# Encoder step with experts: five weight buffers, TensorE in the final sum, rows on VectorE, packed gains, and four unread products

**Profiler page.** One profiled execution on the slowest core, in us unless ns is written; L12 is line 12 of the kernel. 1 busy time (PEld: TensorE's weight loads), 2 busy tenths in 40 slices (PEclk: granted clock), 3 DMA queues, 4 the chain that ended last, 5 costly groups with the idle time before them and its releaser, 6 DMA issues.

```text
span 1308.1 us, 15452 instructions
## 1 busy us (share of the span) xinstructions
PE 1118.4 (85%) x6068; PEld 679.5 (52%) x6068; DVE 418.6 (32%) x907; ACT 285.7 (22%) x584; POOL 211.8 (16%) x227
## 2 busy tenths in 40 slices
PE   4999999997878788899899998899976988887760
PEld 3544555543766677666444556744443544454430
DVE  2001233232646656444442101333442311111115
ACT  2000366643323233120110001322311110111101
POOL 1000254420000101000010000001242322222214
PEclk9999899999789899899899998999997988999995
DMA  9211113011121122410073721054377999999956
GB/s 267 60 43 46 47 65 134 19 58 64 32 104 65 64 81 74 145 54 1 15 266 136 246 90 64 11 189 188 114 309 264 412 416 414 415 414 414 388 202 241
DMA packets 86203, 216.81 MB, mean 166 GB/s; under 512 B 21043, under 2 KB 30131, under 8 KB 77310
## 3 DMA queue, kind: packets, MB, share of 16 engines
q1 hardware_dynamic: 78340, 197.43, 40.5%
q0 software_dynamic: 7760, 18.37, 3.7%
q10 hardware_dynamic: 42, 0.17, 0.1%
HBM read 202.40 MB, written 21.40 MB: 171 GB/s over the span
## 4 chain that ended last, share of the span: by engine, by line
PE 55%; issue 18%; DMA 16%; DVE 5%; POOL 2%; ACT 2%; SPq 2%; POOLq 0%; DVEq 0%; ACTq 0%
PE bank L421 18%; PE bank L417 15%; DMA sb_conv<-w_up 13%; PE bank L2260 4%; PE bank L1082 3%; PE bank L2275 2%; DMA h_rows<-sb_conv 1%; PE bank L1622 1%; PE bank L1692 1%; POOL sb_conv L2140 1%; PE bank L727 1%; PE bank L1087 1%; PE bank L1595 1%; PE bank L747 1%; DMA sb_act_a<-h_rows,sb_attn 1%
## 5 line engine op out<-in xcount | busy, mean ns | idle before, releaser
L421 PE MATMUL bank<-sb_W,sb_act_a 128*128 128x512 f32 x480 | 218.8, 602 | 1.8 <-issue 1.1
L417 PE MATMUL bank<-sb_act_a,sb_W 128*128 128x512 f32 (+1 forms) x768 | 214.2, 437 | 1.3 <-DVE sb_act_a L349 1.3
L417 PEld LDWEIGHTS bank<-sb_act_a,sb_W 128*128 128x128 f32 x768 | 116.4, 192 | 93.6 <-issue 91.7
L421 PEld LDWEIGHTS bank<-sb_W,sb_act_a 128*128 128x128 f32 x480 | 88.3, 192 | 100.5 <-issue 99.4
L2260 PE MATMUL bank<-sb_W,sb_act_b 128*64 128x256 f32 x512 | 70.8, 438 | 19.0 <-DMA sb_W<-w_up 18.1
L1082 PE MATMUL bank<-sb_x 128*128 128x128 f32 x512 | 69.7, 287 | 9.7 <-DVE sb_x L1471 6.2
L1082 PEld LDWEIGHTS bank<-sb_x 128*128 128x128 f32 x512 | 63.1, 198 | 16.5 <-DVE sb_x L1471 6.5
L2260 PEld LDWEIGHTS bank<-sb_W,sb_act_b 128*64 128x64 f32 x512 | 46.8, 158 | 38.7 <-issue 22.7
L2328 DVE TENSOR_TENSOR sb_act_b<-bank,sb_act_b 128x128 f32<-128x128 f32 x34 | 9.9, 291 | 171.6 <-ACT sb_act_b L2309 168.6
L2229 POOL DMA_INDIRECT pair_rows<-sb_act_b,sb_attn x32 | 32.5, 1016 | 193.0 <-DVE sb_act_b L2340 179.2
L2309 ACT ACTIVATE sb_act_b<-bank 128x128 f32<-128x128 f32 x34 | 9.4, 277 | 229.2 <-PE bank L2260 229.2
(11 more groups left out here) (411 smaller groups left out, 1579.6 us busy)
## 6 DMA issues: line engine op xcount, KB each, us to landing
sb_W<-w_gate SPq DMA_DIRECT2D x16, 1024.0 KB, 20.4
sb_W<-w_up SPq DMA_DIRECT2D x16, 1024.0 KB, 25.0
sb_W<-w_down SPq DMA_DIRECT2D x16, 1024.0 KB, 20.2
sb_W<-w_in SPq DMA_DIRECT2D x7, 2048.0 KB, 8.5
sb_conv<-w_gate SPq DMA_DIRECT2D x9, 1024.0 KB
sb_conv<-w_up SPq DMA_DIRECT2D x9, 1024.0 KB
sb_gz<-w_down SPq DMA_DIRECT2D x9, 1024.0 KB, 20.0
sb_act_a<-w_gate SPq DMA_DIRECT2D x9, 1024.0 KB, 20.7
```

What stands on the lines that cost most here:

```text
L417: mm = nc.tensor.matmul(out[:, 0:cols.stop - cols.start], slot(unit)[:, c, m * P:(m + 1) * P], src[:, c, cols], start=c == 0, stop=c == KC ...
L421: mm = nc.tensor.matmul(out[:, :], src[:, c, ja * P:(ja + 1) * P], w, start=c == 0, stop=c == KC - 1)
```

**Starting point.**

| what | value |
|---|---|
| median of three runs | 1303.05 us |
| profiled execution, own time / span | 1309.96 us / 1308.1 us |
| TensorE busy / VectorE / ScalarE / GpSimd, of the span | 85% / 32% / 22% / 16% |
| mean granted TensorE clock | 0.934 |
| 0 to 20 us: TensorE busy, DMA | 5.32 us, 257 GB/s |
| 920 to 940 us: TensorE busy, DMA | 17.59 us, 73 GB/s |
| 980 to 1000 us: TensorE busy, granted clock, DMA | 8.66 us, 0.57, 245 GB/s |
| 1100 to 1200 us: TensorE busy, granted clock, DMA | 84.03 us, 0.91, 415 GB/s |
| 1280 to 1308 us: VectorE busy, DMA | 19.00 us, 256 GB/s |
| 925 to 1000 us: longest waits of TensorE | 9.1 us for the gathered rows (L2251), 4.1 us for ScalarE's L1916 |
| the row product on GpSimd (L2140), its scaling on ScalarE (L330) | 3.92 us, 1.15 us |
| stage of the last tile after its last output product ends at 971.7 | L2140 from 972.56, rows' store issued 979.20, token table 983.1, first gather 988.57 |

**Task.**

```python
h = rmsnorm(x, g_mix)
# h @ w_in -> differential attention heads and gated delta rule heads (short convolution by conv_w)
x = x + mix @ w_out
x = x + cross_attn(rmsnorm(x, g_cross), mem_k, mem_v, w_cq, w_co)
x = x + hier_moe(rmsnorm(x, g_ffn), ...)
y = rmsnorm(x, g_final)

def hier_moe(x, w_grp, b_grp, w_rt, b_rt, w_gate, w_up, w_down):
    grp_prob = softmax(x @ w_grp + b_grp)
    g_top, g_idx = top_k(grp_prob, 1)                    # 1 of 4 groups
    e_logits = (x @ w_rt + b_rt).reshape(N, 4, 8)
    in_grp = take_along_axis(e_logits, g_idx, ...)
    e_top, e_idx = top_k(in_grp, 2)                      # 2 of its 8 experts
    e_w = softmax(e_top) * g_top
    # each token: sum over its two experts of
    #   e_w * (silu(x @ w_gate[e]) * (x @ w_up[e])) @ w_down[e]     1024 -> 256 -> 1024
```

**Patch.** Three further sources of work move, and one buffer is added:

- The gains (four arrays) and the convolution's taps (four) come as one array, by_row, arranged on the host, in one transfer that is issued right after the first tile of x. The first projection is run for the first four tiles' columns before the sample tile is turned.
- The rows for the experts are made by one VectorE operation in place of GpSimd's and ScalarE's. The sample tile is turned and its routing product taken in two halves between the last output product's steps; the counting of the prompt's tokens stands before the last step.
- Five buffers for expert weights in other places; the fifth is loaded in halves: one half in the streams' time, the other and its down weights after the first gather has landed.
- Four 128x512 products of the identity and constants, into a PSUM bank that nobody reads (keep_clock_pe), stand between the routing table and the first turned block.
- In the final sum TensorE adds x and the second result (times a diagonal of w2) in PSUM, and VectorE adds the first; the loads of the results are issued by SyncE instead of GpSimd.

```diff
-SLOTS = 4
+SLOTS = 5
...
-            for m in range(CONV):
-                sp.dma_start(convw[:, :, m], a["conv_w"][0][m].rearrange("(m p) -> p m", p=P),
-                             allow_slow_non_contiguous=True).then_inc(s_small, 16)
...
-            for i, n in enumerate(("g_mix", "g_mem", "g_cross", "g_ffn")):
-                sp.dma_start(gains[:, i, :], a[n][0].rearrange("(c p) -> p c", p=P), allow_slow_non_contiguous=True).then_inc(s_gain, 16)
+            sp.dma_start(x[:, 0, :], a["x_prompt"][0][0:P, :]).then_inc(s_x[0], 16)
+            sp.dma_start(by_row[:, :], a["by_row"][:, :]).then_inc(s_gain, 16)
...
-            for t in range(NT):
+            for t in range(NTP):
                 norm_pe_tile(pe, "mix", t)
+            pe.wait_ge(n_dve["mix"][f"ev{NTP - 1}b"], n_dve["mix"].after(0, f"ev{NTP - 1}b"))
+            run_jobs(pe, ("dq",), act_a, None, [0], range(0, 4))
+            norm_pe_tile(pe, "mix", NTP)
+            run_jobs(pe, ("dq",), act_a, None, [0], range(4, KC))
...
+        def ffn_row_dve(dve, t):
...
+            dve.wait_ge(n_pool["ffn"][f"rn{t}"], n_pool["ffn"].after(0, f"rn{t}"))
...
+            nc.vector.scalar_tensor_tensor(h_row[:, t % 2, :].rearrange("q (c p) -> q c p", c=KC), by_chunk(x[:, t, :]),
+                                           rstd["ffn"][:, t:t + 1], by_chunk(gffn_row), ALU.mult,
+                                           ALU.mult).then_inc(rows_dve.step(f"h{t}"), 1)
...
-        gu_at = [W[:, 0, 0:4096], W[:, 1, 0:4096], conv[:, 0:4096], a_flat[:, 1024:5120]]
+        gu_at = [conv[:, 0:4096], a_flat[:, 1024:5120], W[:, 0, 0:4096], W[:, 1, 0:4096]]
+        gu_halves = [conv[:, 4096:6144], act_b[:, 2816:4864]]
...
             sp.wait_ge(xs_pe["pv"], xs_pe.after(NB - 1, "pv"))
+            for e in range(2, 4):
+                load_gu(e, e, None)
+            for e in range(2):
+                load_down(e, e, None)
+            sp.wait_ge(xs_dve["q"], xs_dve.after(NB - 1, "q"))
+            load_gu(4, 4, None, (1,))
+            sp.wait_ge(s_job, CO_JOBS[-2] + 1)
+            for e in range(2, 4):
+                load_down(e, e, None)
+            sp.wait_ge(s_job, CO_JOBS[-1] + 1)
             for e in range(2):
                 load_gu(e, e, None)
-            sp.wait_ge(s_job, CO_JOBS[-2] + 1)
-            for e in range(2):
-                load_down(e, e, None)
-            sp.wait_ge(s_job, CO_JOBS[-1] + 1)
-            load(2, 2, None)
-            sp.wait_ge(r_pe["lgs"], r_pe.after(0, "lgs"))
-            load(3, 3, None)
+            sp.wait_ge(s_xg[0], 16)
+            load_gu(4, 4, None, (0,))
+            load_down(4, 4, None)
             for e in range(SLOTS, NE):
-                load(e, e % SLOTS, e - SLOTS)
+                load_gu(e, e % SLOTS, e - SLOTS)
+                if e > SLOTS:
+                    load_down(e - 1, (e - 1) % SLOTS, e - 1 - SLOTS)
...
+        def keep_clock_pe(pe):
+            for _ in range(4):
+                nc.tensor.matmul(bank[5][:, :], ident, const[:, 0:512], start=True, stop=True)
...
+        def final_pe(pe):
...
+            def keep(t):
+                for i in range(2):
+                    nc.tensor.matmul(bank[2 * (t % 4) + i][:, :], ident, x[:, t, 512 * i:512 * i + 512], start=True, stop=False)
...
+                pe.wait_ge(s_back[t + NT], 16)
+                for i in range(2):
+                    nc.tensor.matmul(bank[2 * (t % 4) + i][:, :], diag[:, t, :], back[t + NT][:, 512 * i:512 * i + 512],
+                                     start=False, stop=True).then_inc(f_pe.step(f"s{i}"), 1)
...
             route_pe(pe)
+            keep_clock_pe(pe)
             moe_pe(pe)
+            final_pe(pe)
```

More of the change, by code:

```diff
@@ L366, in norm_dve @@
         def norm_dve(dve, k, src, gain, dst):
-            for t in range(NORMS[k] + 1):
-                if t < NORMS[k]:
-                    norm_dve_rows(dve, k, t, src(t))
+            n = NORMS[k]
+            for t in range(n - 1):
+                norm_dve_rows(dve, k, t, src(t))
                 if t >= 1:
                     norm_dve_out(dve, k, t - 1, gain, dst)
+            norm_dve_out(dve, k, n - 2, gain, dst)
+            norm_dve_rows(dve, k, n - 1, src(n - 1))
+            norm_dve_out(dve, k, n - 1, gain, dst)
         def x_tile(t):
@@ L1829, in ffn_turn_pe @@
                 s.arm(pe)
-            n = ORDER.index(("co", t, 1))
+            n = ORDER.index(("co", t, 1 if "b" in half else 0))
             pe.wait_ge(taken(n), taken_count(n))
-            for i, ab in enumerate("ab"):
+            for ab in half:
+                i = "ab".index(ab)
                 if t:
@@ L1881, in first_table, with logits_sample_pe @@
             return mm
-        def route_pe(pe):
[L1884 to L1888, removed]
+        def logits_sample_pe(pe, half):
+            pe.wait_ge(n_dve["ffn"][f"ev{NT - 1}{half}"], n_dve["ffn"].after(0, f"ev{NT - 1}{half}"))
+            pe.wait_ge(taken(CO_JOBS[8]), taken_count(CO_JOBS[8]))
+            for c in range(4) if half == "a" else range(4, KC):
+                mm = nc.tensor.matmul(bank[3][0:64, 0:P], w_route[:, c, :], sample_act[:, c, :], start=c == 0, stop=c == KC - 1)
+            if half == "b":
+                mm.then_inc(r_pe.step("lgs"), 1)
+        def route_pe(pe):
             pe.wait_ge(r_act["lgs"], r_act.after(0, "lgs"))
@@ L2010, in route_prompt_dve, with place_prompt_dve @@
             first_in_dve(dve, slice(0, NTP), NTP).then_inc(r_dve.step("fip"), 1)
+        def place_prompt_dve(dve):
+            dve.wait_ge(r_pe["cump"], r_pe.after(0, "cump"))
+            place_dve(dve, "p", slice(0, NTP), NTP, "b")
         def route_dve(dve):
@@ L2174, in of, with load_gu @@
                 return a[name][0][e] if isinstance(e, int) else a[name][0][bass.ds(e, 1)].rearrange("o r c -> (o r) c")
[L2176 to L2181, removed]
+            def load_gu(e, s, before, halves=(0, 1)):
+                if before is not None:
+                    sp.wait_ge(e_pe["gu"], e_pe.after(before, "gu"))
+                for i in halves if s == 4 else (None,):
+                    for m, name in enumerate(("w_gate", "w_up")):
+                        src = of(name, e).rearrange("(p c) f -> p (c f)", c=KC)
+                        if s == 4:
+                            dst, src = w_gu[s][i][:, m, :, :].rearrange("p c f -> p (c f)"), src[:, D * i:D * i + D]
+                        else:
+                            dst = gu_at[s][:, 2 * D * m:2 * D * m + 2 * D]
+                        sp.dma_start(dst, src).then_inc(s_gu[s], 16)
             def load_down(e, s, before):
@@ L2185, in load_down @@
                     sp.wait_ge(e_pe["d"], e_pe.after(before, "d"))
-                sp.dma_start(w_down[s], of("w_down", e).rearrange("(f p) d -> p f d", p=P)).then_inc(s_down[s], 16)
+                if s == 4:
+                    for f in range(2):
+                        sp.dma_start(w_down[s][f], of("w_down", e)[f * P:f * P + P, :]).then_inc(s_down[s], 16)
+                else:
+                    sp.dma_start(down_at[s].rearrange("p (f d) -> p f d", f=2),
+                                 of("w_down", e).rearrange("(f p) d -> p f d", p=P)).then_inc(s_down[s], 16)
             def load(e, s, before):
@@ L2400, in final_pool @@
                 nc.gpsimd.tensor_tensor(rstd_f[:, c], rstd_f[:, c], C("minus_half")[:, 0:1], ALU.pow).then_inc(f_pool.step("rn"), 1)
+        f_pe = steps("final_pe", "s0 s1")
+        s_landed = sem("pair_rows_landed")
+        def final_pe(pe):
+            f_pe.arm(pe)
+            n = rounds(pe)
+            pe.wait_ge(e_dve["y"], e_dve.after(pe.snap(2 * n + (NE - 1)), "y"))
+            pe.wait_ge(e_act["xt"], e_act.after(pe.snap(2 * n + NE), "xt"))
+            pe.wait_ge(r_dve["dg"], r_dve.after(0, "dg"))
+            def keep(t):
+                for i in range(2):
+                    nc.tensor.matmul(bank[2 * (t % 4) + i][:, :], ident, x[:, t, 512 * i:512 * i + 512], start=True, stop=False)
+            for t in range(NTP):
+                keep(t)
+            for t in range(NT):
+                if t == NTP:
+                    pe.wait_ge(f_dve["x2"], f_dve.after(0, "x2"))
+                    keep(t)
+                pe.wait_ge(s_back[t + NT], 16)
+                for i in range(2):
+                    nc.tensor.matmul(bank[2 * (t % 4) + i][:, :], diag[:, t, :], back[t + NT][:, 512 * i:512 * i + 512],
+                                     start=False, stop=True).then_inc(f_pe.step(f"s{i}"), 1)
         def final_dve(dve):
@@ L2407, in final_dve @@
                 if u < NT:
-                    for k, w in ((0, w1), (1, w2)):
-                        dve.wait_ge(s_back[u + NT * k], 16)
-                        nc.vector.scalar_tensor_tensor(x[:, u, :], back[u + NT * k], w[:, u:u + 1], x[:, u, :], ALU.mult, ALU.add).then_inc(f_dve.step(f"x{k + 1}"), 1)
-                        dve.wait_ge(f_dve[f"x{k + 1}"], f_dve.after(u, f"x{k + 1}"))
+                    dve.wait_ge(s_back[u], 16)
```

(35 more changed lines are left out.)

127 lines of the change are left out of this document (68 added, 59 removed).

**Predicted.** The prediction took the expert stage as bound by weight DMA at 414 GB/s. Savings of 7 us at the start, 17 us from routing and fifth buffer, and 5 us at the end summed to 29 us: 1274 us, range 1263 to 1286.

**Outcome.** The kernel now needs 1.7% less time.

| | before | after |
|---|---|---|
| median | 1303.07 us (4 runs, 1301.93 to 1303.59) | 1280.05 us (4 runs, 1277.26 to 1283.73) |
| ratio of after to before, 95% interval | | 0.9826 (0.98 to 0.9852) |
| the same pair measured again | 1303.12 us (17 runs, 1299.63 to 1308.72) | 1276.31 us (6 runs, 1273.36 to 1280.08), 0.9798 (0.9774 to 0.9822) |
| profiled execution, own time / span | 1309.96 / 1308.1 us | 1277.26 / 1275.4 us |
| TensorE busy, mean granted clock | 1118.4 us, 0.934 | 1131.2 us, 0.955 |

So the two spans stand 32.7 us apart where the medians stand 23.0 apart, and the traces have to be compared stage by stage.

The account below looks back on a forecast made before the run.

Parts of the forecast that it names:

- 7 us at the start: Kernel start: one packed gains transfer and four tiles before the projections, instead of five, save about 7 us.
- 17 us from the routing and the fifth buffer: Routing and expert stream: with the earlier start too, the weight stream ends 17 us sooner.
- 5 us at the end: Final sum: TensorE takes 1.3 us per tile off VectorE, then 12.7 us of loads bound it; about 5 us.
- TensorE's chain passes all of this on: Start: the projections' earlier start, about 7 us, is passed on in full along TensorE's chain.
- The routing: 7 to 9 us: Routing: the wait for ScalarE goes, the last rows are stored sooner; together 7 to 9 us.
- at most 1 us for the unread products: Before the first gather: four products fall in idle time and TensorE still waits after them; at most 1 us.
- TensorE's 4.1 us wait for ScalarE: Routing: TensorE's wait for ScalarE, itself behind GpSimd's row product, goes; 4.1 us.
- The last rows were stored: After the last output product: one 1.3 us VectorE operation lets the last rows be stored 3 us sooner.
- The forecast's way to a slower kernel: Routing: delayed table and colliding preloads make the first gather 15 us later, ending at 1308 us; slower had chance 0.03.
- The fifth buffer: 8.4 us forecast: Expert stage: one expert less in the stream bound by the queues saves 8.4 us.
- divided 250.9 us by 30 experts: Expert stream: 34 experts less the four already loaded leave 30 streamed in 250.9 us, 8.4 us each.
- hidden behind the first product: Fifth buffer: a third is filled before the routing; the rest follows the first gather, hidden behind the first product.

**Why the prediction was about right in time, and where its terms missed.**

The forecast was 1274 us with 1263 to 1286 us as range, by a sum of 7 us at the start, 17 us from the routing and the fifth buffer, and 5 us at the end. The kernel measured 1280.05 us, and 1276.31 us when the pair was measured again (before: 1303.07 and 1303.12 us).

**The main cause.** Five parts, each of which shortens its own stage of one chain, make nearly the whole gain: the packed gains, the rows made on VectorE, the four unread products before the first expert, the fifth weight buffer, and the final sum on TensorE. With all five undone at once and only the changed orders of work left, the kernel took 1301.24 us beside 1301.45 us of before (ratio 0.9996, 0.9977 to 1.0016). In the profiled executions the start went from 128.2 to 124.1 us, the stage of the rows and the routing from 144.8 to 137.8 us, the first expert's product from 5.88 to 3.67 us, the weight stream behind it from 250.9 to 243.9 us, and the tail from 57.6 to 53.7 us. That is 4.1 + 7.0 + 2.2 + 7.0 + 3.9 = 24.2 us; with the second profile of the changed kernel it is 5.3 + 6.8 + 2.2 + 7.3 + 5.8 = 27.4 us. The two measurements by time say 23.0 and 26.8 us. In the stream's 7.0 us are 2.6 us that stay when the five parts are undone; they come from a new order of the weight loads. No single part carries it: undone alone, measured against the second measurement of the changed kernel, they cost 3.6 us (unread products), 8.6 us (fifth buffer), 6.3 us (final sum), 3.7 us (packed gains) and 5.6 us (rows on VectorE), with an uncertainty of some us each.

**How far luck was in it.** The sum was 2 to 6 us too high, and closer than its terms: the start and the fifth buffer were rated too high, and two things that were rated at next to nothing or not at all, the unread products (2.2 us) and a new order of the weight loads (2.6 us), made up for a part of that.

**The start: 7 us forecast, 4.1 and 5.3 us in the two profiles.** The scattered gains were on the chain, as forecast, and left it, and the first projection started at 17.22 and 17.76 us instead of 23.86, close to the forecast 7 us. The step that failed was that TensorE's chain passes all of this on. The turning of the sample tile, 0.87 us, now stands between the projections instead of ahead of them, and in the first profile the first projection ran in part at the lower clock level (granted clock 0.68; 5.37 us, against 3.67 us in the second profile). The forecast also named no bound behind the four turned tiles, and there was one: TensorE waited 2.2 and 1.4 us for the projection's weights, whose transfer landed at 17.09 us in the first profile, behind 2.6 MB of x in the same queue (the weights are 2 MB). With the scattered loads put back alone, the first projection started at 21.85 us.

**The routing: 7 to 9 us with at most 1 us for the unread products forecast, 7.0 and 2.2 us in the trace.** TensorE's 4.1 us wait for ScalarE went, and came back (4.0 us) when the rows alone were given back to GpSimd and ScalarE. The last rows were stored 5.3 us after the last output product instead of 7.5: 2.2 us sooner, not 3, as VectorE took 2.06 us and not 1.3 us for a tile. Why this operation is slower than the final stage's 1.3 us ones on tiles of the same size is not shown. The store stayed at 8.5 us, as forecast. The unread products were rated too low, because the forecast counted only the wait behind them and not the level at which the first expert's product runs: they end 1.46 us before the gathered rows land, where 9.1 us of idleness stood before, and the first product took 3.67 us instead of 5.88; without them alone it took 6.15 us, with the granted clock at 0.50 in the idle time. Put alone into the kernel before they did not show (1302.12 beside 1303.12 us, ratio 0.9972 to 1.0011): 3.2 us of idleness stayed behind them and the product took 5.36 us. The forecast's way to a slower kernel, a table and a first gather delayed by 15 us, did not come: the first gather stood 14.7 us after the last output product instead of 16.9.

**The fifth buffer: 8.4 us forecast, 4.4 us in the trace, the term that missed most.** The stream went from 250.9 to 243.9 us, but only 4.4 of these 7.0 us are the fifth buffer's: with four buffers alone put back the stream took 248.3 us and the kernel 1285.0 us. The other 2.6 us come from a new order of the weight loads, which the forecast did not name. Before, the load of an expert's down weights waited for a product and held back the next expert's gate and up weights in the same queue; the queues moved 37 GB/s from 1006 to 1008 us, and 307 GB/s over the first 15.3 us of the stream. With the next gate and up weights first, and still four buffers, it was 370 GB/s. The mechanism of the forecast was right in kind: the stream is bound by the queues for most of its time, and one expert less is streamed. Two steps of its size were not. It divided 250.9 us by 30 experts where the last product of that stretch is the 33rd of 34 blocks, so that 29 are streamed, 8.65 us each. And it counted the part of the fifth buffer that is loaded after the first gather (2 MB, some 5 us at 414 GB/s) as hidden behind the first product; that load is issued at 972.8 us and the product ends at 977.8 us, so its end still lies in the stream. From the rates of the queues (410, 411 and 254 GB/s in three windows of the changed kernel's stream; 369, 411 and 337 with four buffers) we estimate that the fifth buffer took some 2 MB out of the stream and not the 3 MB of an expert.

**The end: 5 us forecast, 3.9 and 5.8 us in the two profiles.** The bound moved away from VectorE, as forecast, to the loads and then TensorE's sums: the first profile's chain holds 6.47 us of loads and then 10.6 us of products on TensorE, the second's 9.32 us of loads and then 5.4 us of products. With the old stage alone put back the tail took 58.3 us and VectorE's operations stood on the chain again.

**What the forecast did not see.** Splitting the sample tile's turn and its routing product ahead of the last output product brings nothing. With that work put back behind the last output product, the stage took 134.3 us instead of 137.8 and 138.0 us, as the gather waits for the store and not for the table (ready at 967.3 us, gather at 969.16 us). The times (1275.96 us; 1280.05 and 1276.31 us with the new orders) don't separate the two. And 8.5 us of the 32.7 us between the two profiled spans are no part of the change: they lie in a stretch without an edit.

**What stays open.** The worth of the unread products and of the packed gains by time alone is within the scatter of the runs; only their stages in the traces show them. The order of the weight loads was not undone by itself: its 2.6 us are seen in four profiles with four buffers, two of each order, and in no median.

**What to carry to other kernels.**

Cut the traces of two kernels at the same instructions and give each stage its difference before any cause is named; a stage without an edit then shows how much of the total is not the change's. When single undos share one reference, its error enters their sum as often as there are undos: measure the reference with as many runs as the parts together, and undo all parts at once as a check on the sum. Work moved ahead of the last product of a stage pays only if it is what the next stage waits for. In a queue of loads, one that waits for a late product holds back all that stand behind it: put it after those that could go.

**What the runs showed of the hardware.**

- **The same work on TensorE took 711.7 to 720.8 us.** In a stretch of some 3,440 products that no edit touched, TensorE was busy 646.22 us at a granted clock of 0.94 in the kernel before, and 637.71 us at 0.96 in the changed one; eleven profiled executions of ten kernels lay between 711.7 and 720.8 us. Two programs that are the same up to the end of the stretch took 720.8 and 714.0 us. Twelve runs of one kernel spread from 1296.23 to 1305.23 us, the fastest two at a mean clock of 0.943 and 0.944, the slowest two at 0.936 and 0.935. The Trainium skill, "TensorE: Matmul & The Clock Gate", in the part on the HAM clock gate, says that the number of slow products at a kernel's start differs from run to run with the phase of the activity monitor. The runs here agree: the first projection of one and the same kernel took 5.37 us in one profile and 3.67 us in another. That the stretch in the middle has the same cause is not shown.
- **VectorE slowed beside GpSimd.** The comparison of 128x512 that places the prompt's tokens took 0.68 us with GpSimd idle, and 3.20 us when it ran beside GpSimd's 3.85 us row product (the operands of both lie in SBUF). In the kernel before it took 1.78 us, having started 1.22 us before GpSimd's product ended. In both cases it ended 0.5 to 0.6 us after GpSimd's product. The Trainium skill, "GPSIMD Engine Reference", Specifications, lists GpSimd's SBUF interfaces as shared with VectorE, with contention for VectorE operations of two SBUF inputs. That operation has two, and the numbers agree.
- **The first expert's product went with what stood before it.** With 1.46 us between the unread products and the gathered block it took 3.67 us, at a granted clock of 1.00, and as long in six other profiles with 1.6 to 2.0 us between them. With 3.19 us between them, at a clock still at 1.00, it took 5.36 us at a mean of 0.68. With 7.38 and 9.13 us of idleness and no such products the clock was 0.50 in the idle time, and the product took 6.15 and 5.88 us.
